# The first half's residual reaches the output by VectorE block transposes, 32 DMAs and a VectorE add, in place of eight transposes on TensorE

**Profiler page.** The page is one execution under the profiler, slowest core; times in us unless marked ns, Lnnn a source line. Parts: engine busy times, 40 slices in busy tenths (PEclk is TensorE's granted clock), DMA queues, the critical chain, the costliest instruction groups (busy, mean ns, idle before and its releaser), DMA issues.

```text
span 373.8 us, 6330 instructions; the slowest of 8 cores (372.3 to 373.8 us)
## 1 busy us (share of the span) xinstructions
PE 363.3 (97%) x2484; PEld 337.2 (90%) x2484; DVE 266.8 (71%) x410; ACT 215.4 (58%) x349; POOL 41.3 (11%) x68
## 2 busy tenths in 40 slices
PE   4999999999999999999999999999999999999994
PEld 3888888898999999999999999999999998888883
DVE  3594469588777786655799999988888887445321
ACT  4762695888355536545486668666566655434313
POOL 1002103200233350011322000000000000000001
PEclk9999999999999999999999999999999999999999
DMA  7999233355555516656454466665555554555302
GB/s 183 319 317 293 110 115 112 112 170 167 178 187 200 164 67 189 189 188 221 168 173 140 158 196 189 220 200 196 170 177 195 194 170 169 188 205 170 112 2 112
DMA packets 19326, 65.29 MB, mean 175 GB/s; under 512 B 2272, under 2 KB 3424, under 8 KB 19168
## 3 DMA queue, kind: packets, MB, share of 16 engines
q1 hardware_dynamic: 19152, 64.87, 53.4%
q10 hardware_dynamic: 144, 0.01, 0.0%
HBM read 63.82 MB, written 1.05 MB: 174 GB/s over the span
## 4 chain that ended last, share of the span: by engine, by line
PE 96%; DMA 1%; issue 1%; DVE 0%; ACT 0%; POOLq 0%; POOL 0%; ACTq 0%
PE ps L800 90%; PE ps L904 3%; PE ps L848 1%; DMA par<-scales 1%; PE ps L849 1%; PE ps L1003 0%; PE ps L824 0%; PE ps L863 0%; PE ps L861 0%; PE ps L830 0%; DVE scratch L742 0%; ACT w_hi L362 0%; POOLq L69 0%; POOL r_out L749 0%; PE ps L871 0%
## 5 line engine op out<-in xcount | busy, mean ns | idle before, releaser
L472 DVE TENSOR_TENSOR w_lo<-w_raw,w_hi 128x1024 fp32r<-128x1024 f32 x112 | 138.6, 1241 | 69.2 <-ACT w_hi L317 68.7
L317 ACT ACTIVATE w_hi<-w_raw 128x1024 fp32r<-128x1024 f32 x112 | 117.8, 1055 | 96.2 <-PE ps L800 93.9
L800 PE MATMUL ps<-operand_a,w_hi 128*128 128x258 f32 x768 | 138.4, 282 | 0.0
L800 PEld LDWEIGHTS ps<-operand_a,w_hi 128*128 128x128 f32 x768 | 119.0, 189 | 0.0
L800 PE MATMUL ps<-operand_a,w_lo 128*128 128x258 f32 x384 | 108.8, 283 | 0.0
L800 PE MATMUL ps<-operand_b,w_hi 128*128 128x258 f32 x448 | 82.2, 284 | 0.0
L800 PEld LDWEIGHTS ps<-operand_a,w_lo 128*128 128x128 f32 x384 | 72.5, 189 | 0.0
L800 PEld LDWEIGHTS ps<-operand_b,w_hi 128*128 128x128 f32 x448 | 69.3, 189 | 0.3
L800 PE MATMUL ps<-operand_b,w_lo 128*128 128x258 f32 x224 | 63.1, 282 | 0.0
L800 PE MATMUL ps<-w_hi,operand_c 128*128 128x512 f32 x176 | 55.7, 395 | 0.0
L800 PE MATMUL ps<-w_hi,operand_a 128*128 128x512 f32 x168 | 53.2, 395 | 0.0
(11 more groups left out here) (100 smaller groups left out, 301.5 us busy)
## 6 DMA issues: line engine op xcount, KB each, us to landing
w_raw<-weights SPq DMA_DIRECT2D x112, 512.0 KB, 3.4
x<-x_t SPq DMA_DIRECT2D x8, 192.0 KB, 7.7
w_raw<-weights SPq DMA_DIRECT2D x4, 256.0 KB, 5.3
row<-v_bias SPq DMA_DIRECT2D x1, 1024.0 KB, 9.2
out<-scratch SPq DMA_DIRECT2D x4, 256.0 KB, 2.2
b_s<-gate_bias SPq DMA_DIRECT2D x1, 516.0 KB, 10.3
row<-out_gain SPq DMA_DIRECT2D x1, 512.0 KB, 6.1
ws<-gate_w SPq DMA_DIRECT2D x1, 256.0 KB, 9.2
```

The source lines that it names most:

```text
L317: nc.scalar.activation(w_hi[:, p % SPLIT, :], w_raw[:, p % RAW, :], ACT.Copy).then_inc(w_hi_ready, 1)
L472: nc.vector.tensor_tensor(w_lo[:, p % SPLIT, :], w_raw[:, p % RAW, :], w_hi[:, p % SPLIT, :].bitcast(f32), ALU.subtract).then_inc(w_ready, 1)
L800: mm = nc.tensor.matmul(out_ap, left[l], right[r], start=first and n == 0, stop=last and n == 2)
```

**Timings so far.**

- time, median of 3 runs: 376.06 us
- profiled execution: its time / span of its slowest core: 375.54 / 373.8 us
- TensorE matmul busy: 363.3 us (97%)
- VectorE busy / ScalarE busy: 266.8 us (71%) / 215.4 us (58%)
- share of TensorE in the chain of waits that ended last: 96%
- half 0 of the down projection, about: 305.2 to 336.7 us
- VectorE busy in 310 to 320, 320 to 330, 330 to 340 us: 7.76, 3.96, 5.31 us
- mean share of the 16 DMA engines in 310 to 320, 320 to 330, 330 to 340 us: 0.48, 0.54, 0.55
- SyncE's time to issue one panel load: 0.33 us

**Computes.**

```python
x = x + mixer_gmlp(rms_norm(x, a_norm_g), ...)              # x: (1, 2048, 1024) float32
z = causal_dwconv(rms_norm(x, ffn_norm_g) @ w_up, conv_w) + conv_b
g, v = jnp.split(z, 2, axis=-1)
x = x + (jax.nn.silu(g) * v) @ w_down                       # w_down: (2816, 1024)
return rms_norm(x, final_norm_g)
```

**Modification.** The eight transposes at the start of half 0 go, and its first products open the banks. VectorE turns the upper four feature tiles of `x` within 32x32 blocks, in two iterations near the start of half 0, into `turned`, which lies in scratch space behind `prod_32`. SyncE issues four DMAs behind each of eight panel loads (D0+10 to D0+17); each moves one block row and column of `turned` for one `c` into `y`, 32 partitions by 4 pieces of 32 float32. They wait for the last product of the FFN, since `y` lies over the buffers it was made in. After half 0 VectorE adds the banks to `y`, ScalarE squares `y` and no longer the banks, and VectorE multiplies `y` by the gain in place.

```diff
+    BLOCK_MOVES = 2
+    TURN_AT, MOVE_AT = 1, 10
+        turned = scratch[:, at + 2 * TOKENS:at + 2 * TOKENS + TOKENS * COLS // P].rearrange("p (m n) -> p m n", m=COLS // P)
...
+                n = (p - D0 - MOVE_AT) * BLOCK_MOVES
+                for a, b in [divmod(i, P // BLOCK) for i in range(n, n + BLOCK_MOVES) if 0 <= i < (P // BLOCK) ** 2]:
+                    sp.wait_ge(residual_turned, COLS // P)
+                    sp.wait_ge(prod_ready, FT)
+                    for c in range(2):
+                        t0 = c * P + b * BLOCK
+                        into = y[b * BLOCK:(b + 1) * BLOCK, c, 0, :].rearrange("p (m f) -> p m f", f=P)
+                        sp.dma_start(into[:, :, a * BLOCK:(a + 1) * BLOCK],
+                                     turned[a * BLOCK:(a + 1) * BLOCK, :, t0:t0 + BLOCK]).then_inc(residual_moved, 16)
...
-                        nc.scalar.activation(squares[:, :], ps[:, D_BANKS[0][c], :], ACT.Square,
+                        act.wait_ge(residual_added, c + 1)
+                        nc.scalar.activation(squares[:, :], y[:, c, 0, :], ACT.Square,
                                              accum_out=ss_out[:, 0, c:c + 1]).then_inc(out_squared, 1)
...
+                if 0 <= p - D0 - TURN_AT < 2:
+                    for m in range(2 * (p - D0 - TURN_AT), 2 * (p - D0 - TURN_AT) + 2):
+                        nc.vector.transpose(turned[:, m, :], x[:, m, P:CH * P]).then_inc(residual_turned, 1)
+
                 if p == D0 + DQ - 1:
+                    dve.wait_ge(w_used, p + 1)
+                    dve.wait_ge(residual_moved, 16 * 2 * (P // BLOCK) ** 2)
+                    for c in range(2):
+                        nc.vector.tensor_tensor(y[:, c, 0, :], y[:, c, 0, :], ps[:, D_BANKS[0][c], :],
+                                                ALU.add).then_inc(residual_added, 1)
                     dve.wait_ge(g_out_loaded, 16)
                     for c in range(2):
                         dve.wait_ge(out_squared, c + 1)
-                        nc.vector.tensor_tensor(y[:, c, 0, :], ps[:, D_BANKS[0][c], :], g_out[:, 0:COLS],
+                        nc.vector.tensor_tensor(y[:, c, 0, :], y[:, c, 0, :], g_out[:, 0:COLS],
                                                 ALU.mult).then_inc(y_gained, 1)
...
-                               weight_cols(D0 + half * DQ + q, t), False, 2 * q + t == FT - 1)
+                               weight_cols(D0 + half * DQ + q, t), half + q + t == 0, 2 * q + t == FT - 1)
...
-                for c in range(2):
-                    if half == 0:
-                        pe.wait_ge(r_wide_ready, 3)
-                    else:
-                        pe.wait_ge(tapped, 2 * UP)
+                if half == 0:
+                    pe.wait_ge(r_wide_ready, 3)
+                else:
+                    pe.wait_ge(tapped, 2 * UP)
+                for c in range(2 if half else 0):
                     for m in range(COLS // P):
                         nc.tensor.matmul(ps[:, D_BANKS[half][c], m * P:(m + 1) * P],
```

More of the change, by code:

```diff
@@ L248, in program @@
         prod_ready = sem("prod_ready")
+        residual_turned = sem("residual_turned")
+        residual_moved = sem("residual_moved")
+        residual_added = sem("residual_added")
         half_down = sem("half_down")
```

**Estimate beforehand.** The prediction took TensorE to bound the kernel; removing half 0's eight transposes gives back 0.8 to 1.0 us, and the added work, with about 2 us of slack, costs nothing: 375.1 us, 8 times in 10 between 374.3 and 378.0.

**Effect.** The edit cost 1.2% of the run time.

With the change the kernel took 380.3 and 380.6 us, against 375.96 us before: 1.012 times as long, 95% interval 1.0102 to 1.0138, about 4.5 us slower. The forecast was 375.1 us, with a range from 374.3 to 378.0. The profiled execution took 380.3 us; its slowest core, core 1, spans 378.6 us.

The account below looks back on a forecast made before the run.

Parts of the forecast that it names:

- the term for the last moves: After half 0's end T: last four moves issued from T to about T+1.7 us, landed by about T+5.
- The gain: Start of half 0 on TensorE: taking out the eight transposes gives back 0.8 to 1.0 us, the whole gain.
- The need: In half 1, TensorE needs panel D0+15's split at T+12.2 us, after 1.0 us of transposes and four panels of 2.8.
- 2 us of slack: Panel D0+15's split ends near T+10 us, TensorE needs it at T+12.2, so nothing of the added work reaches TensorE.
- The rival: 128-byte pieces pile up at the DMA engines, last moves land near T+12, TensorE waits some 5 us; about 380 us, no own chance.

**Why the prediction was wrong.**

- **The main cause.** The change made the kernel about 4.5 us slower because SyncE could not issue the 32 small DMAs in time that move the turned residual (the moves). Each took it 0.59 us, four and a panel load 3.25 us, in panels of 2.80 us. The last landed 11.3 us behind the end of half 0, the first output half of the down projection. VectorE, which adds what they bring, stood still before it for 8.70 us, and with it the split of the next panels; TensorE then waited 3.63 us on the slowest core, and its clock fell. With the same moves shared between SyncE and ScalarE the kernel took 375.54 us, with half as many DMAs of twice the pieces 375.71 us, and with the moves eight panels earlier 375.41 us, against 380.3 us with the change and 376.23 us for the kernel before beside these three: in each the same bytes still move, only not late, and in none does TensorE wait.
- **The step that failed** is the term for the last moves: issued "from T to about T+1.7 us", landed "by about T+5", T being the end of half 0. They were issued until T+8.2, and the last landed at T+11.3. The 1.7 us took all issues at the panel load's 0.33 us, and it took SyncE to be waiting for VectorE's splits as before. The 6.5 us between T+1.7 and T+8.2 are 0.7 for a late start (mostly because VectorE's block transposes were not done yet), 3.2 for seven panels at 0.45, 1.1 for one long issue, and 1.5 for the last load and its four moves, which take 3.2 us instead of 1.7. The landing itself, about 3.1 us behind the last issue, was right.
- **The trace of before had a warning.** There SyncE took 0.33 us for a panel load only where a pause stood ahead of it. At the start, where issues follow each other, each took between 0.4 and 0.8 us, a panel load too. Such rows are `par` with 836 bytes for each partition, `ws` with 2 KB, and the broadcasts into `row` and `b_s`:

```profile
5.00 0.71 SPq L290 DMA_DIRECT2D w_raw<-weights  x1
5.75 0.64 SPq L293 DMA_DIRECT2D par<-params  x1
...
20.39 0.43 SPq L295 DMA_DIRECT2D row<-v_bias  x1
22.55 0.33 SPq L290 DMA_DIRECT2D w_raw<-weights  x1
22.92 0.70 SPq L297 DMA_DIRECT2D ws<-gate_w  x1
24.52 0.33 SPq L290 DMA_DIRECT2D w_raw<-weights  x1
24.89 0.59 SPq L299 DMA_DIRECT2D b_s<-gate_bias  x1
```

  At 0.6 us for each, four moves and a load of 0.33 us are 2.7 us, and 2.9 with the gaps of 0.04 us between issues: about the whole panel of 2.80 us. So a backlog could have been named as a risk; its size could not be read there.
- **The gain was right in kind and a little smaller.** 0.8 to 1.0 us were forecast for taking out the eight transposes, 0.74 us came on TensorE. Without the moves and the wait for them the kernel took 375.22 us, 1.0 us under the 376.23 us before, close to the 375.1 us forecast.
- **The need was right.** The time at which TensorE would need the next split panel (D0+15) was forecast as T+12.2, it was T+12.0; from the landing to that panel's split 5 us were forecast, to its first product it was 4.5. So 2 us of slack stood in a sum whose one term was short by 6. That the time still stayed within 2% of before, as forecast with 0.92, is luck and no merit of that sum, which held no stall at all.
- **The rival named the time and the wrong mechanism.** It gave 380 us if the 128-byte pieces pile up in the DMA engines. They did not: the slowest core's engines were 0.74 and 0.65 busy while the moves ran late, and with the same pieces issued by SyncE and ScalarE together they were 0.89 busy and the kernel was 4.8 us shorter.
- **The clock was not in the sum.** Behind the stall the granted clock was 0.54 and 0.61 for four microseconds, which cost about 1.5 us on the slowest core.

The Trainium skill, page "DMA: Bandwidth & Descriptors", section "Issuing engines are not separate DMA queues", says that issuing from several engines saves only the issuer's time, "which is usually small relative to the DMA itself". The trace agrees with the first half: from two engines the moves landed no sooner after their issue (4.6 and 4.8 us against 3.0). For one DMA the second half holds too (0.59 us against 3.0), but in a row of 40 issues on one engine it was the issuer's time that set the end.

**What to carry to other kernels.**

Cost a queue of small DMAs by the issue time of DMAs in the trace that also follow each other without a pause, and not by that of one issued behind a pause, times their number, against the period in which they must go; where the issuing engine needs more than a period, the backlog adds up over all periods, and whoever waits for the last DMA waits for all of it. Fewer DMAs with more pieces, a second issuing engine, or an earlier start each took it off the path here. A wait that stands in program order ahead of work for the bounding engine has a deadline: work it out from both sides, and see how much one wrong term would take from it.

**What the runs showed of the hardware.**

- A DMA of 32 partitions by 4 pieces of 128 bytes took SyncE 587 ns to issue, one with 8 pieces 592 ns, and ScalarE 598 ns (medians of the slowest cores). A 512 KB panel load took 0.33 us where a pause stood ahead of it and 0.57 us right behind the moves. A move issued by ScalarE took 0.59 us behind a pause of 1.5 us too; SyncE's moves came right behind another issue, but for the first of the changed kernel, which took 0.74 us.
- Some single issues took up to 1.1 us longer, on every core of the changed kernel one between 332 and 337 us, and in the other kernels with moves too: a move took 1.18 us at most with 16 DMAs, 1.65 us with the moves earlier and 2.45 us with two issuing engines. What holds them up is open.
- The clock fell behind the stall on some cores and not on others: on cores 0, 1, 4 and 5 (TensorE waited 2.8 to 3.6 us) and on core 7 (1.8 us) the granted clock from 350 to 360 us was 0.83 or 0.84, on cores 2, 3 and 6 (2.2, 1.4 and 2.1 us) it was 1.00. The five had spans of 375.9 to 378.6 us, the three of 373.8 to 375.8 us.
